# A streaming-encoder layer in fp32: the opening of the input projection rebuilt around four weight lists and a first block in halves

## The chip, the cores and the metric

One core of a Trainium2 chip runs the whole layer. The time is the device time of one launch in microseconds (us). TensorE (PE in the profile) multiplies, and its weight loads (PEld) are instructions of their own; VectorE is DVE, ScalarE is ACT, GpSimd is POOL, and SyncE (SP) issues most DMAs. ACT issues some DMAs too.

## The reference

```python
h = layer_norm(x, in_ln_g, in_ln_b)                 # x (1, 2048, 1024) float32
proj = h @ w_in                                     # 1792 columns: q 512, k 128, v 128, u 1024
q, k, v, u = split(proj)
q, k = partial_rotary(q, positions), partial_rotary(k, positions)
attn = swa_gqa_with_sinks(q, k, v, sinks)           # chunks of 64, window of 2 chunks
a, gate = split(u)
conv = silu(layer_norm(causal_depthwise_conv(a * sigmoid(gate), conv_w, conv_b)))   # 31 taps, 512 channels
h = layer_norm(ALPHA * h + concat(attn, conv) @ w_o)
h = layer_norm(ALPHA * h + conv_gated_mlp(h))       # up 1024 -> 5632, conv of 3, gelu gate, down
```

## The kernel before, in words

The program is one block with hand-written semaphores. Each engine has its own list of instructions in a fixed order, and no planner moves anything. Three stages follow each other on TensorE: the input projection (`phase_project`), attention with the output projection (the first part of `phase_rest`), and the gated MLP. The change touches the first stage only.

**Lists.** The 1792 columns of `w_in` are 14 lists of 128 columns: `a` 0 to 3 and `gate` 0 to 3 (the two halves of u), and `qkv` 0 to 5 (0 to 3 are q, 4 is k, 5 is v). `STREAM` (L66) gives their order. The 2048 tokens are four blocks of 512 (`BLK`), each of four rows (row tiles) of 128 tokens. Every fp32 product is made of three fp32r matmuls per 128 input channels (L254: high by high, high by low, low by high), so a list takes 24 matmuls of 512 columns for one block. ACT makes a list's high part (`weights_hi`, L302), POOL its low part (`weights_lo`, L455).

**Opening.** The first `OPEN` = 3 lists are multiplied block by block while the blocks are still being normalised. For one block: DVE (three rows) and ACT (one row, `moments`, L309 to L316) take mean and variance; DVE adds eps (L524), ACT takes the square root (`block_root`, L306), DVE refines the reciprocal (L117 to L121); DVE subtracts the mean and multiplies by the gain (`scale`, L542), and then by rstd and adds the bias (`shift`, L552). The last row goes over ACT (`norm_last`, L323), DVE and POOL (`shift_last`, L460) instead. TensorE turns each row (`transposes`, L658, eight at a time), ACT writes the turned high part (`hi_of`, L328) and DVE the low part (`lo_of`, L557). TensorE's order puts the transposes of block n among the products of block n-1, at the steps of `AHEAD` (a step is three matmuls). Ahead of the first product TensorE runs dummy transposes (`keep_busy`, L682). `take_a`, `take_gate`, `take_q` are the ACT instructions that read a finished product out of PSUM. `take_gate` uses Sigmoid and `block_root` uses Sqrt, each with its table.

**Stream.** Then the other lists run one after the other over all four blocks, in four PSUM banks (`lists`). All the while the four depthwise convolutions (one per `a`/`gate` pair) run beside them: the even taps on DVE (L627 to L648), the odd taps as products on ACT (`tap_products`, L411) and sums on POOL (`tap_sums`, L492). DVE starts when the opening's last product is done (`pad_ok`, L478 to L479). The odd taps of convolutions 0 to 2 are spread over the `a` and `gate` lists of the next pair, those of convolution 3 over two of the q lists (`take_qkv`, L421). A finished convolution is stored by ACT (`store_conv`, L426 to L429) after the list that `CONV_DONE` names.

**Seam to attention.** The last list (v) is issued by `phase_rest`, interleaved with the first tile of attention. The order there is fixed: TensorE waits for `con_ld`, `pads_ok` and `sink_ok`, then runs `means(first)` (L2420), which waits for `conv_sum_ok`, then `scores(first)` (L2430), and only then the products of the last list. SP's order ahead of it is

```python
sp.wait_ge(head.conv_ok, CT + 1)                 # the fourth convolution is out
load_trig(...)                                   # eight DMAs, L1110
sp.wait_ge(head.conv_free, 16 * (CT + 2))        # ... and stored in DRAM
...                                              # identity, ones, gains, sinks: L1226 to L1229
load_conv(Tile(0, 0)); load_conv(Tile(0, 1))     # L1218
stored(NB * 4)                                   # the k list's first block is in DRAM
load_qk(Tile(0, 0))                              # L1186, L1187, turned halves L1117, L1118
```

and POOL then makes, in this order, the rotated k and q (L1414 to L1451) and the sum of the convolutions (`sum_conv`, L1458 and L1461), on which `means(first)` waits.

## Time and profile before

| what | value |
|---|---|
| median of three runs | 1901.73 us (1900.45 to 1901.87) |
| the profiled execution, first to last instruction (its own time is known by this span alone) | 1897.6 us |
| TensorE busy | 1859.7 us (98%), 8632 matmuls |
| DVE, ACT, POOL busy | 1515.5, 959.7 and 894.1 us (80%, 51%, 47%) |
| mean granted TensorE clock | 0.997 of 2.4 GHz |

The profile is one execution. TensorE's busy time runs from a matmul's start to its modelled end, and matmuls overlap, so the distance between the starts of matmuls is what an amount of work costs, and the idle time in brackets is what a wait costs. For an engine off TensorE's path, idle time is no loss in itself; what counts is when its result is ready and when TensorE reaches the instruction that needs it.

### The profile page before, as it was taken

To read this page: it belongs to the slowest core of one execution; us is meant where nothing else is said; L and a number is where in the kernel's file an instruction comes from. 1 tells how busy PE (TensorE), PEld (TensorE's weight loads), DVE (VectorE), ACT (ScalarE), POOL (GpSimd) and SP (SyncE) were. 2 spreads that over 40 slices of the span, in tenths; PEclk is the share of its full clock that TensorE was granted. 3 is DMA by queue.
4 is the path that set the end of the run, shared out by engine and by line. 5 is a ranking of instruction groups with operands and counts; after the bars stand their busy time and mean duration, and the time that the engine had idled before them with its cause. 6 is when DMAs were issued, how large, how long until landed. Compare 5 with 4: busy or idle time off the path is not lost.

```text
span 1897.6 us, 27021 instructions
## 1 busy us (share of the span) xinstructions
PE 1859.7 (98%) x8632; PEld 1526.1 (80%) x8632; DVE 1515.5 (80%) x1926; ACT 959.7 (51%) x1503; POOL 894.1 (47%) x666
## 2 busy tenths in 40 slices
PE   8999999999999799999999999999999999999998
PEld 7788888777777688888888778888888788888886
DVE  8777994799998887888888988878787755776787
ACT  4555662777778544444445544444444432232453
POOL 2169994266675354345445544444442875430000
PEclk9999999999999999999999999999999999999999
DMA  7411123644563423333334333232324644587554
GB/s 279 175 44 44 44 83 123 207 132 142 172 207 116 144 106 130 130 116 105 122 138 172 118 116 111 99 111 94 106 104 157 189 153 142 163 265 246 183 170 145
DMA packets 201829, 265.80 MB, mean 140 GB/s; under 512 B 12320, under 2 KB 131360, under 8 KB 200480
## 3 DMA queue, kind: packets, MB, share of 16 engines
q1 hardware_dynamic: 188096, 229.32, 36.7%
q10 hardware_dynamic: 13664, 35.66, 5.1%
q8 instruction: 32, 0.52, 0.1%
q14 instruction: 37, 0.30, 0.1%
HBM read 177.18 MB, written 87.75 MB: 140 GB/s over the span
## 4 chain that ended last, share of the span: by engine, by line
PE 72%; DVE 11%; issue 5%; ACT 4%; DMA 4%; POOL 3%; SPq 1%; DVEq 0%; POOLq 0%; ACTq 0%
PE u_mm L2408 35%; PE d_y L2837 21%; PE a_mm L254 14%; DMA u_w_raw<-w_up 2%; ACT m_ce L1781 1%; PE m_y L2457 1%; ACT m_tps L1773 1%; DVE m_stat L2192 1%; DVE m_top L2236 1%; DVE m_den L2249 1%; DVE u_forms L1962 1%; DVE u_w_lo L1953 1%; PE a_acc L658 1%; DMA d_wd_raw<-w_down 1%; ACT m_probT L1828 1%
## 5 line engine op out<-in xcount | busy, mean ns | idle before, releaser
L2408 PE MATMUL u_mm<-u_forms,u_w_hi 128*128 128x512 f32 x2464 | 761.1, 390 | 8.7 <-DVE u_forms L1962 3.4
L2408 PEld LDWEIGHTS u_mm<-u_forms,u_w_hi 128*128 128x128 f32 x2464 | 462.2, 188 | 108.8 <-issue 11.0
L2408 PE MATMUL u_mm<-u_forms,u_w_lo 128*128 128x512 f32 x1232 | 479.9, 390 | 0.0
L2837 PE MATMUL d_y<-d_wd,d_a_hi 128*128 128x512 f32 x1232 | 379.4, 389 | 2.6 <-DVE d_a_lo L1054 2.0
L254 PE MATMUL a_mm<-a_hT,a_w_hi 128*128 128x512 f32 x896 | 278.1, 392 | 1.5 <-DVE a_hT L557 1.5
L2837 PEld LDWEIGHTS d_y<-d_wd,d_a_hi 128*128 128x128 f32 x1232 | 231.1, 188 | 51.3 <-DVE d_a_lo L1054 2.4
L2408 PEld LDWEIGHTS u_mm<-u_forms,u_w_lo 128*128 128x128 f32 x1232 | 231.5, 188 | 48.2
L2837 PE MATMUL d_y<-d_wd,d_a_lo 128*128 128x512 f32 x616 | 239.6, 389 | 0.0
L1993 DVE SCALAR_TENSOR_TENSOR u_y<-u_z,u_taps,u_y 128x1024 f32<-128x1024 f32 x176 | 222.6, 1287 | 10.4 <-DVE u_z L2007 3.2
L254 PEld LDWEIGHTS a_mm<-a_hT,a_w_hi 128*128 128x128 f32 x896 | 166.7, 188 | 37.0 <-DVE a_hT L557 3.0
L1363 POOL TENSOR_TENSOR u_w_sum<-u_w_raw 128x512 f32<-128x512 f32 x44 | 59.4, 1349 | 263.9 <-DMA u_w_raw<-w_up 258.2
L1953 DVE TENSOR_TENSOR u_w_lo<-u_w_raw,u_w_hi 128x512 fp32r<-128x512 f32 x132 | 145.3, 1102 | 38.8 <-ACT u_w_hi L1551 38.7
L254 PE MATMUL a_mm<-a_hT,a_w_lo 128*128 128x512 f32 x448 | 174.7, 390 | 0.0
L1038 ACT CAST d_a_hi<-d_a_raw 128x1408 fp32r<-128x1408 f32 x56 | 77.0, 1375 | 180.3 <-PE d_y L2837 175.4
L1551 ACT CAST u_w_hi<-u_w_sum 128x512 fp32r<-128x512 f32 x176 | 105.9, 621 | 95.8 <-PE u_mm L2408 41.1
L1373 POOL TENSOR_TENSOR u_w_sum<-u_w_raw,u_w_sum 128x512 f32<-128x512 f32 x44 | 62.3, 1416 | 180.8 <-DVE u_w_lo L1953 180.8
L2457 PE MATMUL m_y<-m_wo,m_mix_hi 128*128 128x512 f32 x512 | 141.9, 402 | 1.6 <-ACT m_mix_hi L1746 1.4
L492 POOL TENSOR_TENSOR a_gb<-a_gb,a_spare 128x512 f32<-128x512 f32 x112 | 130.1, 1206 | 24.3 <-ACT a_spare L411 24.3
L1953 DVE TENSOR_TENSOR u_w_lo<-u_w_sum,u_w_hi 128x512 fp32r<-128x512 f32 x176 | 129.6, 750 | 12.7 <-ACT u_w_hi L1551 11.4
L1054 DVE TENSOR_TENSOR d_a_lo<-d_a_raw,d_a_hi 128x1408 fp32r<-128x1408 f32 x56 | 103.6, 1850 | 40.0 <-ACT d_a_hi L1038 39.8
L2837 PEld LDWEIGHTS d_y<-d_wd,d_a_lo 128*128 128x128 f32 x616 | 115.7, 188 | 24.1
L1604 ACT ACTIVATE u_gy<-u_y 128x1024 f32<-128x1024 f32 x44 | 45.2, 1028 | 153.9 <-DVE u_y L1993 153.9
(250 smaller groups left out, 2944.8 us busy)
## 6 DMA issues: line engine op xcount, KB each, us to landing
u_w_raw<-w_up SPq DMA_DIRECT2D x44, 1024.0 KB, 5.2
d_a_raw<-gated_scr SPq DMA_DIRECT2D x56, 704.0 KB, 5.3
gated_scr<-u_s SPq DMA_DIRECT2D x88, 256.0 KB, 2.0
...
a_xs<-x SPq DMA_DIRECT2D x16, 512.0 KB, 5.7
m_h_in<-h_scr SPq DMA_DIRECT2D x16, 512.0 KB, 3.9
h_scr<-m_r SPq DMA_DIRECT2D x16, 512.0 KB, 4.7
```

The source lines that it names most:

```text
L254: last = nc.tensor.matmul(mm[bank][:], w[:, k, :], hT[n][:, part, k, :], start=(k == 0 and w is hi and part == HI_PART), stop=(k == KT - 1 ...
L492: nc.gpsimd.tensor_tensor(p, p, prod[:, i % 2, 0:size], ALU.add).then_inc(part_ok, 1)
L1038: nc.scalar.copy(a_hi[:, u % 2, :, :], a_raw[:, u % 2, :, :]).then_inc(ahi_ok, 1)
L1054: nc.vector.tensor_tensor(a_lo[:, u % 2, :, :], a_raw[:, u % 2, :, :], a_hi[:, u % 2, :, :].bitcast(F32), ALU.subtract).then_inc(alo_ok, 1)
L1363: nc.gpsimd.tensor_tensor(w_sum[:, 0, :, :], a21, raw_of(Q4), ALU.add).then_inc(sum_ok, 1)
L1373: nc.gpsimd.tensor_tensor(w_sum[:, 0, :, :], raw_of(Q2), w_sum[:, 1, :, :], ALU.subtract).then_inc(sum_ok, 1)
L1551: nc.scalar.copy(w_hi[:, s, :, :], left_of(s)).then_inc(whi_ok, 1)
L1953: nc.vector.tensor_tensor(w_lo[:, s, :, :], left_of(s), w_hi[:, s, :, :].bitcast(F32), ALU.subtract).then_inc(wlo_ok, 1)
L1993: v = nc.vector.scalar_tensor_tensor(out=y[:, m, :], in0=z[:, m, k:k + SPAN], scalar=tap(st, m, k), in1=y[:, m, :], op0=ALU.mult, op1=ALU.add)
L2408: last = nc.tensor.matmul(mm[BANK[s]][:], w[:, s, k, :], forms[:, POS[s], part, k, :], start=(s in FRESH and k == 0 and w is w_hi and part ...
L2457: m = nc.tensor.matmul(ym[:, at], a[:, c.slot, k, :], wo_part(part, k)[:, at], start=opens, stop=closes)
L2837: m = nc.tensor.matmul(dy[u % BANKS][:], a[:, u % 2, k, :], wd[:, ph % 2, k, part, :], start=(k == 0 and a is a_hi and part == HI_PART), s ...
```

## The change

The order of the lists moves `qkv` 1 up: four lists (`a` 0, `gate` 0, `qkv` 0, `qkv` 1) are in the opening. The fourth gets its own high and low tiles (`w4_hi`, `w4_lo`) and takes its raw data in the first list's raw tile. The first block is normalised in two pairs of rows, each with its own square root, all shifts of it on DVE, ACT taking the moments of row 2. Its products are made for 256 tokens at a time (`half_sweeps`): all four lists for rows 0 and 1, then all four for rows 2 and 3, with the transposes of its rows 2 and 3 and of block 1's four rows in between (`IN_HALVES`). SP issues the loads in the order in which the pairs need them, the identity goes to ACT's queue. After the opening nine lists are left instead of ten; the odd taps of convolution 3 stay on the first two q lists behind the last `gate` (now `qkv` 2 and 3), and its store stays behind `qkv` 3. `phase_rest` is not touched.

```diff
-STREAM = [("a", 0), ("gate", 0), ("qkv", 0)] + [(_kind, _j) for _j in range(1, CT) for _kind in ("a", "gate")]
-STREAM += [("qkv", _j) for _j in range(1, QT)]
-OPEN = 3
+STREAM = [("a", 0), ("gate", 0), ("qkv", 0), ("qkv", 1)] + [(_kind, _j) for _j in range(1, CT) for _kind in ("a", "gate")]
+STREAM += [("qkv", _j) for _j in range(2, QT)]
+OPEN = 4
...
+        w4_hi, w4_lo = sb("a_w4_hi", [P, KT, P], F32R), sb("a_w4_lo", [P, KT, P], F32R)
...
-        CONV_DONE = [("a", 2), ("a", 3), ("qkv", 1), ("qkv", 3)]
+        CONV_DONE = [("a", 2), ("a", 3), ("qkv", 2), ("qkv", 3)]
...
-        BY_ACT, BY_DVE = 1, (0, 2, 3)
+        ACT_ROW = (2, 1, 1, 1)
...
+        def slot_of(i):
+            return i if i < 2 else (i + 1) % 2
...
-        def product(hi, lo, n, k, bank):
+            return (w_ld[i], 16) if i < 2 else (w_ld[slot_of(i)], 16 * ((i - 3) // 2 + 2))
+        def product(hi, lo, n, k, bank, cols=slice(0, BLK)):
             for w, part in ((hi, HI_PART), (hi, LO_PART), (lo, HI_PART)):
-                last = nc.tensor.matmul(mm[bank][:], w[:, k, :], hT[n][:, part, k, :],
+                last = nc.tensor.matmul(mm[bank][:, cols], w[:, k, :], hT[n][:, part, k, cols],
...
-            sp.dma_start(ident[:], con[:, CON_ID:CON_ID + P]).then_inc(con_ld, 16)
-            for r in range(RB):
-                sp.dma_start(xs[:, r, :], x[bass.ts(r, P), :]).then_inc(x_ld[r], 16)
-            sp.dma_start(g_bc, row_to_all(ln_g)).then_inc(g_ld, 16)
-            sp.dma_start(b_bc, row_to_all(ln_b)).then_inc(b_ld, 16)
...
-            for i in range(OPEN):
-                load_list(i)
+            first_row(0)
+            first_row(1)
+            sp.dma_start(g_bc, row_to_all(ln_g)).then_inc(g_ld, 16)
+            sp.dma_start(b_bc, row_to_all(ln_b)).then_inc(b_ld, 16)
+            load_list(0)
+            first_row(2)
+            first_row(3)
+            load_list(1)
+            load_list(2)
+            reload(0, 0)
+            reload(0, 1)
+            store(0, 0)
+            store(0, 1)
+            sp.wait_ge(wlo_ok, 1)
+            load_list(3)
             sp.dma_start(taps[:], par[:, PAR_TAPS:PAR_TAPS + CT * TAPS].rearrange("p (c t) -> p c t", c=CT)).then_inc(pos_ld, 16)
             sp.dma_start(cbias[:], par[:, PAR_CB:PAR_CB + CT]).then_inc(pos_ld, 16)
-            for n in range(NB - 1):
+            reload(0, 2)
+            reload(0, 3)
+            store(0, 2)
+            store(0, 3)
+            for n in range(1, NB - 1):
                 reload(n, 0)
                 for r in range(1, RB):
                     reload(n, r)
                     store(n, r - 1)
                 store(n, RB - 1)
-            for i in range(OPEN, OPEN + 2):
-                sp.wait_ge(wlo_ok, i - OPEN + 1)
-                load_list(i)
+            sp.wait_ge(wlo_ok, 2)
+            load_list(4)
+            sp.wait_ge(wlo_ok, 4)
+            load_list(5)
             for r in range(RB):
                 store(NB - 1, r)
-            for i in range(OPEN + 2, len(STREAM)):
+            for i in range(6, len(STREAM)):
...
+            def take_early_q(n, j):
+                e = OPEN * n + 2 + j
+                act.wait_ge(mm_ok, e + 1)
+                act.wait_ge(q_st[j], 16 * (n + 1))
+                nc.scalar.copy(q_out[:, j, :], mm[2 + j][:]).then_inc(mm_free, 1)
+                act.wait_ge(mm_free, e + 1)
+                act.dma_start(qkv_scr[j, :, bass.ts(n, BLK)], q_out[:, j, :]).then_inc(q_st[j], 16)
+            act.dma_start(ident[:], con[:, CON_ID:CON_ID + P]).then_inc(con_ld, 16)
...
-            moments(0)
-            block_root(0)
-            norm_last(0)
+            take_root(1, 0, 2)
             hi_of(0, 0)
             weights_hi(0)
             hi_of(0, 1)
             weights_hi(1)
+            moments(0)
+            take_root(2, 2, RB)
+            weights_hi(2)
+            weights_hi(3)
             hi_of(0, 2)
             hi_of(0, 3)
             moments(1)
-            weights_hi(2)
-            for n in range(1, NB):
-                e = OPEN * (n - 1)
-                block_root(n)
-                norm_last(n)
-                take_a(e, 0, n - 1, 1)
-                hi_of(n, 0)
-                hi_of(n, 1)
-                take_gate(e + 1, n - 1, 2)
-                hi_of(n, 2)
-                hi_of(n, 3)
-                if n < NB - 1:
-                    moments(n + 1)
-                take_q(e + 2, n - 1, 3)
-                store_q(e + 2, n - 1)
-            e = OPEN * (NB - 1)
-            take_a(e, 0, NB - 1, 1)
-            weights_hi(3)
-            take_gate(e + 1, NB - 1, 2)
+            take_root(3, 0, RB)
+            nc.scalar.preload_act_table(ACT.Sigmoid)
+            norm_last(1)
+            take_a(0, 0, 0, 0)
+            take_gate(1, 0, 1)
+            hi_of(1, 0)
+            take_early_q(0, 0)
+            hi_of(1, 1)
+            moments(2)
+            hi_of(1, 2)
+            take_early_q(0, 1)
+            hi_of(1, 3)
+            take_root(4, 0, RB)
+            take_a(OPEN, 0, 1, 0)
+            norm_last(2)
+            take_gate(OPEN + 1, 1, 1)
+            hi_of(2, 0)
+            hi_of(2, 1)
+            hi_of(2, 2)
+            take_early_q(1, 0)
+            hi_of(2, 3)
+            moments(3)
+            take_early_q(1, 1)
+            take_root(5, 0, RB)
+            norm_last(3)
+            take_a(2 * OPEN, 0, 2, 0)
+            hi_of(3, 0)
+            hi_of(3, 1)
+            take_gate(2 * OPEN + 1, 2, 1)
+            hi_of(3, 2)
+            hi_of(3, 3)
+            take_early_q(2, 0)
+            take_early_q(2, 1)
+            take_a(3 * OPEN, 0, 3, 0)
+            take_gate(3 * OPEN + 1, 3, 1)
             weights_hi(4)
-            take_q(e + 2, NB - 1, 3)
-            store_q(e + 2, NB - 1)
+            take_early_q(3, 0)
+            weights_hi(5)
+            take_early_q(3, 1)
...
-                    if 1 <= j < 3:
-                        tap_products(CT - 1, NB * (j - 1) + n)
+                    if j < 4:
+                        tap_products(CT - 1, NB * (j - 2) + n)
...
-            pool.wait_ge(b_ld, 16)
-            shift_last(0)
             for i in range(OPEN):
                 weights_lo(i)
             for n in range(1, NB):
                 shift_last(n)
                 gate(OPEN * (n - 1) + 1, 0, n - 1)
-            weights_lo(3)
             gate(OPEN * (NB - 1) + 1, 0, NB - 1)
             weights_lo(4)
+            weights_lo(5)
...
+            def roots(count, first, last):
+                at = slice(first, last)
+                nc.vector.tensor_scalar(veps[:, at], mv[:, at, 1], EPS, None, ALU.add).then_inc(veps_ok, 1)
+                dve.wait_ge(root_ok, count)
+                chain.inc(nc.vector.reciprocal(inv[:, at], root[:, at]))
+                dve.wait_ge(veps_ok, count)
+                refine_rstd(nc, chain, rstd[:, at], veps[:, at], inv[:, at], tmp[:, at])
+                chain.wait()
...
-            for r in BY_DVE:
-                stats(0, r)
-            block_stats(0)
+            for r in range(HALF_ROWS):
+                dve.wait_ge(x_ld[r], 16)
+                half_stats(0, r, 0)
+                half_stats(0, r, 1)
+            chain.wait()
+            for r in range(HALF_ROWS):
+                aggregate(r)
+            chain.wait()
+            roots(1, 0, HALF_ROWS)
             dve.wait_ge(g_ld, 16)
-            rows(0)
+            for r in range(HALF_ROWS):
+                scale(0, r)
+                shift(0, r)
+            lo_of(0, 0)
+            dve.wait_ge(x_ld[3], 16)
+            half_stats(0, 3, 0)
+            lo_of(0, 1)
+            half_stats(0, 3, 1)
+            chain.wait()
+            aggregate(3)
+            chain.wait()
+            dve.wait_ge(moment_ok, 3)
+            roots(2, HALF_ROWS, RB)
+            assert chain.n == OPENING
+            for r in range(HALF_ROWS, RB):
+                scale(0, r)
+                shift(0, r)
             stats(1, 0)
             lo_of(0, 2)
+            stats(1, 2)
...
+            def half_sweeps(first, last):
+                for at in range(first, last):
+                    half, step = divmod(at, OPEN * KT)
+                    i, k = divmod(step, KT)
+                    if step == 0:
+                        pe.wait_ge(lo_ok, 2 * half + 2)
+                    if half == 0 and k == 0:
+                        pe.wait_ge(wlo_ok, i + 1)
+                    m = product(list_hi(i), list_lo(i), 0, k, i, slice(half * (BLK // 2), (half + 1) * (BLK // 2)))
+                    if half == 1 and k == KT - 1:
+                        m.then_inc(mm_ok, 1)
...
-            AHEAD = {1: (14, 17, 19, 21), 2: (12, 15, 18, 21), 3: (12, 15, 18, 21)}
+            IN_HALVES = ((0, 2, 17), (0, 3, 25), (1, 0, ALL + 18), (1, 1, ALL + 25), (1, 2, 2 * ALL), (1, 3, 2 * ALL))
+            AHEAD = {2: (16, 20, 23, 27), 3: (8, 13, 16, 21)}
...
-            with pe.Fori(0, 9) as _:
+            with pe.Fori(0, 8) as _:
                 keep_busy(8)
-            for r, count in enumerate((8, 16, 0, 16)):
-                transposes(0, r)
-                keep_busy(count)
-            for n in range(1, NB):
+            transposes(0, 0)
+            keep_busy(16)
+            transposes(0, 1)
+            keep_busy(16)
+            done = 0
+            for n, r, at in IN_HALVES:
+                half_sweeps(done, at)
+                transposes(n, r)
+                done = at
+            for n in range(2, NB):
...
-            with pe.Fori(0, (len(STREAM) - OPEN) // 2) as q:
-                lists(2 * q + OPEN, 0)
-                lists(2 * q + (OPEN + 1), 1)
+            lists(OPEN, 1)
+            with pe.Fori(0, (LAST - OPEN - 1) // 2) as q:
+                lists(2 * q + (OPEN + 1), 0)
+                lists(2 * q + (OPEN + 2), 1)
...
-    nc = bacc.Bacc("TRN2", target_bir_lowering=False, num_devices=1)
+    nc = bacc.Bacc("TRN2", target_bir_lowering=False, num_devices=1, dynamic_dma_scratch_size=512)
```

`stats`, `block_stats`, `scale`, `shift`, `row_ready` and `row_read` change only in which row and which count they wait for; `take_root` is `block_root` for a range of rows.

## Rows read from the trace of the kernel before

**Rows 1.** The page, busy time of TensorE over the whole span.

```profile
PE 1859.7 (98%) x8632; PEld 1526.1 (80%) x8632; DVE 1515.5 (80%) x1926; ACT 959.7 (51%) x1503; POOL 894.1 (47%) x666
```

**Rows 2.** Busy time of each engine (and instructions), PEclk, DMA share, GB/s, by stretch.

```profile
12.93:16.34 3.41, 0.00 (x1) 0.00 (x1) 3.41 (x4) 1.04 (x1) 0.00 (x0) 1.00 1.04 392
17.40:20.60 3.20, 3.20 (x17) 3.19 (x16) 3.20 (x4) 1.97 (x2) 0.00 (x0) 0.50 0.76 289
27.05:106.10 79.05, 77.70 (x384) 63.30 (x385) 56.75 (x88) 37.93 (x49) 19.77 (x11) 1.00 0.45 165
106.10:323.90 217.80, 217.80 (x962) 180.34 (x961) 175.46 (x150) 116.10 (x174) 171.00 (x147) 1.00 0.19 67
```

**Rows 3.** Timeline, 0 to 28 us: start, duration, instruction, [idle before <-releaser].

```profile
5.13 1.29 DVE L516 BATCH_NORM_STATS2 a_stat<-a_xs 128x6 f32<-128x512 f32 x2 [5.13 <-DMA a_xs<-x]
5.52 0.67 SPq L268 DMA_DIRECT2D a_q_out<-w_in  x1
...
6.72 1.06 ACT L311 ACTIVATE a_spare<-a_xs 128x1024 f32<-128x1024 f32 x1 [4.67 <-DMA a_xs<-x]
...
9.19 0.18 ACT L315 ACTIVATION_READ_ACCUMULATOR a_spare<-a_xs,a_mean_part 128x1 f32 x1
9.52 1.29 DVE L516 BATCH_NORM_STATS2 a_stat<-a_xs 128x6 f32<-128x512 f32 x2 [0.16 <-DMA a_xs<-x]
...
12.62 2.47 DVE L542 SCALAR_TENSOR_TENSOR a_h_rows<-a_xs,a_mv,a_gb 128x1024 f32<-128x1024 f32 x2
...
23.49 4.74 POOL L455 TENSOR_TENSOR a_w_lo<-a_w_raw,a_w_hi 128x1024 fp32r<-128x1024 f32 x2
...
24.55 2.44 DVE L557 TENSOR_TENSOR a_hT<-a_acc,a_hT 128x1024 fp32r<-128x1024 f32 x2
...
27.05 0.73 PE L254 MATMUL a_mm<-a_hT,a_w_hi 128*128 128x512 f32 x2 [0.62 <-DVE a_hT L557]
```

**Rows 4.** DMA issues up to 13 us: KB each, us from issue to landing.

```profile
a_q_out<-w_in SPq DMA_DIRECT2D x1, 512.0 KB, 11.2
```

**Rows 5.** Timeline, blocks 1 and 2 of the opening (TensorE, ACT, DVE).

```profile
48.37 0.73 PE L254 MATMUL a_mm<-a_hT,a_w_hi 128*128 128x512 f32 x2 [0.33 <-DVE a_hT L557]
...
69.02 0.73 PE L254 MATMUL a_mm<-a_hT,a_w_hi 128*128 128x512 f32 x2 [0.27 <-DVE a_hT L557]
...
50.47 1.28 ACT L306 ACT_TABLE_LOAD   x1 [0.44 <-ACT a_q_out L346]
...
55.34 1.28 DVE L552 SCALAR_TENSOR_TENSOR a_h_rows<-a_h_rows,a_vs,a_gb 128x1024 f32<-128x1024 f32 x1
```

**Rows 6.** Weight loads by shape (busy, mean ns | idle), and a timeline row of narrow matmuls.

```profile
L254 PEld LDWEIGHTS a_mm<-a_hT,a_w_hi 128*128 128x128 f32 x896 | 166.7, 188 | 37.0 <-DVE a_hT L557 3.0
...
L2430 PEld LDWEIGHTS m_score<-m_kr,m_qr 64*128 64x128 f32 x256 | 15.5, 187 | 5.6 <-issue 5.4
...
324.24 1.16 PE L2430 MATMUL m_score<-m_kr,m_qr 64*128 64x128 f32 x16
```

**Rows 7.** Timeline, end of the opening to the first tile of attention, by engine.

```profile
106.53 0.12 POOL L479 MEMSET a_glu<- 128x30 f32 x1 [1.49 <-PE a_mm L254]
...
158.30 1.23 DVE L643 TENSOR_TENSOR a_xs<-a_acc,a_gb 128x1024 f32 x1 [11.54 <-POOL a_gb L492]
...
294.76 1.22 DVE L648 TENSOR_TENSOR a_xs<-a_xs,a_acc 128x1024 f32 x1
...
298.01 1.31 SPq L1110 DMA_DIRECT2D m_sin<-trig_scr  x4
...
303.71 0.34 ACTq L429 DMA_DIRECT2D conv_scr<-a_xs  x1
308.12 0.36 SPq L1226 DMA_DIRECT2D m_ident<-con  x1
...
321.81 0.46 POOL L1461 TENSOR_TENSOR m_conv_sum<-m_conv_pair 128x128 f32<-128x128 f32 x1
323.93 0.39 PE L2420 MATMUL m_aux<-m_conv_sum,m_ones 128*128 128x128 f32 x2
```

89 lines of the change are left out of this document (46 added, 43 removed).

## Prediction, made blind

> **What bounds the kernel now.** I read the page first: TensorE is busy 98% of the span and DVE 80% [rows 1], so time is lost only where TensorE waits, or where it starts late. Then the stretches: TensorE does its first real product at 27.05, idles 79.05 - 77.70 = 1.35 us from there to 106.10, and not at all from 106.10 to 323.90 [rows 2, 3]. That last stretch is ten lists (the stream's ten before the v list), 21.78 us each; 962 matmuls make one per 0.227 us, so a step of three is 0.68 us. The opening is a late start, the stream is solid. So I followed two questions: how early can the first product be, and who is late when the ten lists become nine.
>
> Blocks 1 and 2 begin their products at 48.37 and 69.02 [rows 5]: 20.65 us for 24 steps (16.35) and four groups of transposes with their small waits, so about 1.0 us for one group of transposes.
>
> **The first product.** SP issues x's rows ahead of everything. Row 0 of x lands at 5.13, the third list at 5.52 + 11.2 = 16.7 [rows 3, 4]: eight transfers of 512 KB later, 1.45 us each. In the new order, with the identity's issue (I take 0.4 us) gone to ACT's queue, row 0 lands at 4.7, row 1 at 6.2, the bias at 9.1, list 0 at 10.5, row 3 at 13.4 and list 2 at 16.3.
> - DVE: statistics of row 1 until 7.6. From the end of the last statistics to the first scale it took 12.62 - 10.81 = 1.81 us before [rows 3]; with two rows and no `nmr` about 1.6. Scale 1.25 and shift 1.28 each [rows 3, 5]: row 0 ready at 11.8, row 1 at 14.3.
> - TensorE turns them at 11.8 and 14.6. It has dummies until then, so the idle 3.41 us of before [rows 2] is gone.
> - ACT: a pass over 1024 columns takes it 1.06 [rows 3]. High half of row 0, list 0's high part, high half of row 1 at 15.7 to 16.7. POOL: list 0's low part takes 2.37 [rows 3], ready at 17.5. DVE: low half of row 1 (1.22 [rows 3]) at 16.7 to 17.9.
> The first product comes at 17.9 in place of 27.05: **-9.1 us**.
>
> **What it pays for that, in the opening.**
> - Two groups of transposes that lay before the first product now lie among the products: +2.0.
> - 96 matmuls of 512 columns become 192 of 256. No 256-column fp32r matmul is in the trace. Upper bound: one per weight load of 0.188 us. Lower bound: half of 0.227, 0.114. Nearest row: the narrow matmuls of the scores are 16 in 1.16 us, at most 0.073 us each for 128 columns with the last one's run-out in it, though each has a load of 187 ns [rows 6]; so the load doesn't set the distance there, and 256 columns take at most 0.146. I take 0.12, near the lower end: 192 x 0.12 - 96 x 0.227 = +1.3 (from 0.0 to +14.3).
> - Waits. List 2's low part: ACT makes its high part only after the moments of row 2, 2.65 us from 6.72 to 9.37 before [rows 3]; started at 17.7 they end at 20.3, the square root follows, the high part at 21.9, the low at 24.3. TensorE is at that list after 16 steps of 0.36, at 23.7: +0.6. List 3 has its raw data at about 23 (issued after list 0's low part, behind four row transfers), its low part at 26.7, and is needed at about 28: hidden.
> - Block 1's last rows. After the transposes of row 3 TensorE has no step of block 0 left (before, three). At that point, about 47.5, ACT has the moments of block 2 (2.65) and the reading and store of an early q list ahead of the high half of row 3, and DVE two more statistics. By my walk DVE ends the low half at 51.6: +4.1. TensorE stood 3.41 us before, and its clock was 0.50 for 3.20 us of the work behind it [rows 2]; 4.1 us idle should do the same, +1.6.
> - Block 3's first row. The square root now stands behind the reading of block 1's last q list (about 0.2 of latency and, from ACT's 1.06 for 1024 columns, 0.6 for 512) and its store (the 0.44 in brackets at the table load); from the table load's start at 50.47 to the end of the first shift at 56.62 it is 6.15 [rows 5]. In all 7.3 us. TensorE is there after 8 steps, 5.4: +1.9.
> - The 1.35 us of waits before [rows 2] are mostly replaced: -1.3.
> Sum of the opening: -9.1 + 2.0 + 1.3 + 0.6 + 4.1 + 1.6 + 1.9 - 1.3 = **+1.1 us**. Block 0's other waits hold with some tenths to spare, block 2's rows by about 2.
>
> At the halves a rule can be weighed. The load of 188 ns plus 512 columns would not fit in the 0.227 us of the stream [rows 2, 6], so the load is hidden. The Trainium skill (TensorE: Matmul & The Clock Gate, "The mechanism") says that a weight load overlaps a running matmul only when its row group differs, and "LDWEIGHTS (loading the stationary operand)" gives columns / 1.2, 107 ns for 128. By that rule 96 more loads would cost an estimated 10.2 us more, an outcome next to rival 2. The trace disagrees with it: all these loads are of all rows, and run beside the matmuls.
>
> **What moves: the seam to attention.** This part the change does not speak of. Everything from the end of the opening (106.5, where POOL clears the pad and DVE starts the convolutions [rows 7]) is paced by DVE, ACT and POOL, and hangs on that end alone: the fourth convolution is out at 294.76 + 1.22 = 295.98, 189.5 us later. TensorE comes to `means(first)` at 323.93, ten lists after it; in the new kernel nine lists after it. I count in times of before from the end of the opening: TensorE arrives at 323.93 - 21.78 = 302.15. The convolutions do not shorten: convolutions 0 to 2 have their odd taps in the same lists, and the fourth has them again in the first two q lists.
> - Before, the store of the fourth convolution was issued at 303.71 (ACT, behind the third q list), the identity's load at 308.12 waited for it (4.41), and the sum of the convolutions was ready at 321.81 + 0.46 = 322.27, 14.15 after that; 1.66 us before TensorE came [rows 7].
> - Now the store stands behind the second q list, whose odd taps the convolution itself needs; so ACT waits there already, and the store goes at 296.1, as soon as the convolution is out. The identity loads at 300.5 (SP's trigonometric loads ahead of it are issued by 299.32 [rows 7], so they don't bind). These 14.15 us are SP issuing DMAs one after the other, a landing, the rotation and the sums on POOL: none of them gets shorter. Ready at 314.65.
> - TensorE stands 314.65 - 302.15 = **+12.5 us**. Nothing is queued that it could do: `means(first)` and `scores(first)` stand ahead of the v list in its order. Bounds: with a store so quick that SP's trigonometric loads bind, 11.4; with the store's 4.41 and the 14.15 a tenth longer, 14.4.
> - After it the clock: as at the start, 3.20 us at 0.50 [rows 2]: +1.6.
> Sum of the seam: +12.5 + 1.6 = **+14.1 us**.
>
> Total: 1897.6 + 1.1 + 14.1 = 1912.8 for the span; the median of before lies 4.1 us above the profiled span, so **1916.9 us**, 0.8% slower.
>
> **Rivals.**
> 1. *The seam holds, no slower than before.* One mechanism: the fourth convolution is out early enough. It must be out 12.5 us sooner after the opening, at 177 us in place of 189.5; below 8 us of that the kernel is slower. For it: DVE stands 11.54 us for POOL in the first convolution alone [rows 7], so its own work would allow it if ACT and POOL went faster. Against: POOL's sums of it wait for TensorE's first two lists in any case, and no instruction of convolutions 0 to 2 moves. Price nil: 1901.7 + 1.1 = 1902.8; if the wait at block 1 is absent too (5.7 with its clock), 1897.1.
> 2. *The load bounds the halves*: one matmul per 0.188. 192 x 0.068 = 13.1 us more; of it the 0.6 for list 2, 1.8 of block 1's wait and its clock (1.6) come back: +9.1, 1926.0.
> 3. *The opening gains what it is meant to*, as ACT and DVE are ahead of my walk: no 4.1 and no 1.6 at block 1, and no 1.9 at block 3. 1916.9 - 7.6 = 1909.3, still slower.
> 4. *The first product is not earlier than about 22*, as the loads share the bandwidth otherwise than I lay them out: +4 of which the later waits give back 1: 1920.
>
> **How the numbers follow.** Forecast with rival 4 as its upper side: 0.63 (its own range 1911 to 1921). Rival 3: 0.14. Rival 2: 0.06. Rival 1: 0.17, of which 0.10 at about 1903 and 0.07 at 1897 and below. Range 1902 to 1922: it leaves out rival 2 and the faster end of rival 1. Within 0.2% (3.8 us, about what a measurement of this kernel can tell from no change) lies the 0.10 of rival 1, with 0.01 from the tails; faster 0.08; slower 0.81.
>
> **What the profile of the changed kernel would show.** First 256-column product near 18, not 27. Their distance: 0.12. TensorE idle about 4 us before block 1's first 512-column product, at the transposes of block 3's first row about 2. From the end of the opening to the fourth convolution's end again 189 to 190 us. Most of all, one idle of 11 to 14 us on TensorE just ahead of `means(first)` (L2420), ended by POOL's sum of the convolutions, with a granted clock of 0.5 for about 3 us after it. If TensorE goes through the seam without a stop, the forecast is wrong in its main step; if the stop is there and the total is still below 1908, my walk through the opening is wrong.

## The result, and the profile after

The kernel after takes 1918.27 us (median of four runs, 1917.01 to 1920.5), the one before 1901.32 in the runs beside it. The ratio is 1.0093, 95% interval 1.0079 to 1.0107: 0.9% slower, 17 us. The profiled execution has a span of 1918.7 us, 21.1 more than that of before; its own time, 1920.5, was the longest of its four runs, so the traces show about 4 us more difference than the medians.

First the waits of TensorE in the first 400 us of the kernel after (columns: what waited and for whom, us in total, times, the longest).

```profile
PE m_aux L2529 <- POOL m_conv_sum L1570: 13.7, 1, 13.7
PE a_mm L784 <- DMA a_ident<-con: 5.0, 1, 5.0
PE a_mm L266 <- DVE a_hT L626: 4.9, 3, 3.9
PE a_acc L749 <- DVE a_xs L621: 1.8, 1, 1.8
...
PE a_mm L266 <- POOL a_w_lo L510: 1.1, 1, 1.1
...
PE a_acc L749 <- DVE a_h_rows L621: 0.5, 1, 0.5
```

The first line is new: TensorE went through this place at 323.93 without a stop [rows 7], and now stands 13.7 us ahead of the means for POOL's sum of the convolutions. The 3.4 us in front of the transposes of the first row [rows 2] are gone; 3.9 at block 1 and 1.8 at block 3's first row have come.

The opening in the timeline of the same kernel (start, duration, engine, line, and in brackets the idle before it and what ended it):

```profile
19.36 0.51 PE L266 MATMUL a_mm<-a_hT,a_w_hi 128*128 128x256 f32 x2 [0.61 <-DVE a_hT L626]
19.70 0.28 PE L266 MATMUL a_mm<-a_hT,a_w_lo 128*128 128x256 f32 x1
19.82 0.40 PE L266 MATMUL a_mm<-a_hT,a_w_hi 128*128 128x256 f32 x2
20.06 0.28 PE L266 MATMUL a_mm<-a_hT,a_w_lo 128*128 128x256 f32 x1
...
56.14 1.22 PE L266 MATMUL a_mm<-a_hT,a_w_hi 128*128 128x512 f32 x2 [3.87 <-DVE a_hT L626]
```

The first product is at 19.36 where it was at 27.05 [rows 3], and the half products follow each other 0.12 us apart (three from 19.70 to 20.06 and so on). Yet the opening ends later: POOL clears the pad at 134.3, and with one list more in it (21.78 us) the old one would have ended at 106.5 + 21.8 = 128.3 [rows 7]. So it costs 6.0 us in place of saving any.

The seam in the timeline of the kernel after:

```profile
323.74 0.34 ACTq L484 DMA_DIRECT2D conv_scr<-a_xs  x1
...
329.09 0.36 SPq L1335 DMA_DIRECT2D m_ident<-con  x1
...
338.52 1.53 POOL L1523 TENSOR_TENSOR m_qk_cos<-m_qk_in,m_cos 128x640 f32<-128x640 f32 x1 [10.43 <-DMA m_qk_in<-qkv_scr]
...
343.13 0.45 POOL L1570 TENSOR_TENSOR m_conv_sum<-m_conv_pair 128x128 f32<-128x128 f32 x1
...
343.73 0.77 PE L2529 MATMUL m_aux<-m_conv_sum,m_ones 128*128 128x128 f32 x2 [13.69 <-POOL m_conv_sum L1570]
344.42 2.08 PE L2539 MATMUL m_score<-m_kr,m_qr 64*128 64x128 f32 x16
```

The fourth convolution is out at 323.7 (its store is issued there), 189.4 us after the end of the opening (189.5 before), and the sum of the convolutions is done at 343.58, 19.9 us behind it. The 16 scores take 2.08 us where they took 1.16 [rows 6]. The windows say why (columns: stretch and length; busy time and count of TensorE, its weight loads, DVE, ACT and POOL; granted clock; DMA share; GB/s):

```profile
28.60:31.40 2.80, 2.80 (x15) 2.80 (x15) 2.76 (x2) 1.02 (x1) 1.17 (x1) 0.50 0.00 0
343.70:349.10 5.40, 5.37 (x24) 4.43 (x25) 2.33 (x6) 0.44 (x1) 1.55 (x1) 0.50 0.56 110
349.10:354.80 5.70, 5.64 (x25) 4.32 (x24) 2.59 (x8) 1.69 (x6) 2.53 (x5) 1.00 0.29 55
```

After the idle 13.7 us the engine runs at its lower level, 0.50 (1.2 GHz), for 5.4 us, which costs 2.7. It does so for 2.8 us after the short waits around 27 us too, but that cost nothing at block 1, as the table of the opening further down shows.

Where the 21.1 us of the span lie, read from the starts of four operations in each trace (POOL's clearing of the pad, which ends the opening; the first mean; the first product of the MLP's up projection; the first of its down projection):

```
                     opening end   means   MLP 1st   MLP 2nd    span
before                  106.5      323.9    608.6    1467.0    1897.6
after                   134.3      343.7    631.3    1489.9    1918.7
after - before     +6.0 (+21.8)    +19.8    +22.7     +22.9     +21.1
```

The difference is complete before the MLP: 6.0 of the opening, 13.7 of the seam, about 2.9 of the attention that begins at the lower clock. The 1.6 us less from the start of the MLP to the end are within what the traces differ by there in any case: that part takes 1287.4 us in after, 1289.0 in before, 1289.0 in E7 and 1291.4 in E2 (the experiments are told below), none of which changes it.

### The profile page after: what moved, and what is told of

It reads as the page before. It is cut to its first block, busy times and chain, and to the rows that moved or that the text cites. A ratio compares the mean times of both kernels' runs of the same rounds, so it can differ in the third digit from the quotient of the medians.

```text
span 1918.7 us, 27175 instructions
## 1 busy us (share of the span) xinstructions
PE 1866.2 (97%) x8712; PEld 1536.4 (80%) x8712; DVE 1519.3 (79%) x1931; ACT 958.9 (50%) x1503; POOL 895.0 (47%) x665
## 4 chain that ended last, share of the span: by engine, by line
PE 63%; DVE 11%; issue 11%; POOL 5%; ACT 5%; DMA 3%; SPq 1%; DVEq 0%; POOLq 0%; ACTq 0%
PE u_mm L2517 35%; PE d_y L2946 20%; PE a_mm L266 5%; POOL a_gb L545 2%; DMA u_w_raw<-w_up 2%; PE m_y L2566 1%; ACT m_ce L1890 1%; ACT m_tps L1882 1%; DVE m_stat L2301 1%; DVE m_top L2345 1%; DVE m_den L2358 1%; DVE u_forms L2071 1%; DVE u_w_lo L2062 1%; PE a_acc L749 1%; ACT m_probT L1937 1%
## 5 line engine op out<-in xcount | busy, mean ns | idle before, releaser
L266 PE MATMUL a_mm<-a_hT,a_w_hi 128*128 128x512 f32 (+1 forms) x960 | 286.1, 382 | 6.0 <-DVE a_hT L626 4.9
L266 PEld LDWEIGHTS a_mm<-a_hT,a_w_hi 128*128 128x128 f32 x960 | 178.2, 192 | 39.7 <-DVE a_hT L626 5.6
L266 PE MATMUL a_mm<-a_hT,a_w_lo 128*128 128x512 f32 (+1 forms) x480 | 182.0, 379 | 0.0
```

The source lines that it names most:

```text
L266: last = nc.tensor.matmul(mm[bank][:, cols], w[:, k, :], hT[n][:, part, k, cols], start=(k == 0 and w is hi and part == HI_PART), stop=(k ...
```

## Experiments

**E0, the kernel after again**, as a control beside E4 to E6.

> The changed kernel again, beside the three that follow, so that they can be compared on one chip: 1917 to 1920.

Measured: 1920.60 us, ratio 1.0110 (1.0094 to 1.0127); in its trace the seam's wait is 13.5, the opening ends at 134.7, the MLP starts at 631.5. Between these two executions of one program the three starts move by some tenths, but the first product moves by 1.7 us (19.36 and 21.07), and the medians of the two sets of runs differ by over 2 us (1918.27 and 1920.60). Effects of 1 to 3 us are therefore read below from the traces. Each trace is one execution: over the six whose opening has the same instructions (after, E0, E1, E3, E7, E10) the opening ends between 133.7 and 134.9, so a difference under about 1 us there says nothing by itself.

**E1, DVE's part of the convolution shortened** (kernel after; part of the computation is left out):

```
-  OPS = 1 + 2 * ETAPS + 2
+  USED = ETAPS - 6
+  OPS = 1 + 2 * USED + 2
-  for k in range(1, ETAPS):
+  for k in range(1, USED):
```

> The changed kernel with the last 6 of the 15 pairs of DVE's tap instructions left out of every convolution (part of the computation is left out). Convolutions 0 to 2 end when POOL's sums do and should end as before; the fourth is DVE's alone and comes 12 x 1.19 = 14.3 us earlier. Seam theory (TensorE's wait ahead of means(first) is the fourth convolution's lateness carried through, one for one): the wait of 13.7 us vanishes, and with the clock's 1.6 the time falls by 14 to 16 us to about 1903. Rival (the wait has another cause, such as the k list's store or SP's queue of loads by itself): the wait shrinks by less than 5 us and the time stays above 1910.

Measured: 1918.82 us, ratio 1.0093 (1.0075 to 1.0110). The expectation missed, and showed something I had wrong: DVE isn't what paces the convolutions. Taking 12 operations of 1.19 us, 14.3 us, per convolution from it made the fourth come out only 3.0 us earlier (320.7 for 323.7; 2.6 counted from the end of the opening), because DVE then waits for POOL's odd taps. The waits of TensorE and one row of DVE in E1:

```profile
PE m_aux L2530 <- POOL m_conv_sum L1571: 11.2, 1, 11.2
...
317.10 1.23 DVE L735 TENSOR_TENSOR a_xs<-a_acc,a_gb 128x1024 f32 x1 [11.60 <-POOL a_gb L545]
```

The seam did get 2.5 us shorter, and the MLP started 2.4 us earlier.

**E2, the same in the kernel before**, where TensorE comes last at the seam.

> The same 6 pairs of tap instructions left out of the kernel before (part of the computation is left out), as a control. Seam theory: TensorE never waited there, so the fourth convolution's 14.3 us bring nothing: within 1 us of 1901.3. Rival (less DVE work makes the kernel faster by itself, through less contention or earlier buffers): faster by 3 us or more, and the gain of the other run would not be the seam's.

Measured: 1900.91 us, ratio 1.0002 (0.9991 to 1.0012); means at 324.1, span 1900.1. Nothing. In before the convolution has room (the sum is ready 1.66 us before TensorE comes [rows 7]) and is not on the path; in after it is. It is a weak control: here too the fourth convolution came out only 2.4 us earlier (293.5 for 296.0), not the 14.3 expected.

**E3, work put into the seam's wait** (kernel after, complete): two of the v list's four blocks ahead of the means.

```
+  head.products(pe, 0, 0, KT)
+  head.products(pe, 1, 0, KT)
   pe.wait_ge(con_ld, 16 * 5)
   ...
   means(first)
   scores(first)
-  head.products(pe, 0, 0, KT)
-  head.products(pe, 1, 0, 2)
+  head.products(pe, 2, 0, KT)
```

> The changed kernel, all its work kept; TensorE runs the v list's blocks 0 and 1 ahead of means(first) and scores(first), and blocks 2 and 3 between the steps of the first tile. Seam theory: TensorE arrives 10.9 us later at means(first), so 2 to 3 us of its wait are left and the clock doesn't fall; about 2 us more may come back as waits in the first tile, whose softmax has less to hide behind. Time 1904 to 1907. Rival (the wait follows TensorE, because what it waits for needs the v list or its buffers): the wait stays above 10 us and the time above 1915.

Measured: 1914.74 us, ratio 1.0075 (1.0059 to 1.0092): 3.5 us less than after by the medians, with intervals that overlap (1.0079 to 1.0107 for after); in the trace the MLP starts 9.0 us earlier and the span is 7.6 shorter. That is less than the 10.9 by which the wait fell, and the time missed the 1904 to 1907 expected. The waits of TensorE in E3:

```profile
PE m_aux L2529 <- POOL m_conv_sum L1570: 2.8, 1, 2.8
PE m_aux L2547 <- DVE m_prob L2353: 1.8, 1, 1.8
```

The wait in front of the means fell by 10.9 as it should, but with half of the v list used up there, the attention's own steps lack cover: 1.8 us for DVE's probabilities are new. The clock fell as well, though it was not expected to: it was 0.52 from 343.6 to 347.1, just behind the means. The seam's wait is real and fillable, and what one fills it with is missing elsewhere.

**E4, the low parts of lists 2 and 3 on DVE in place of POOL** (kernel after, complete). Its reason is a pair of rows of after that I had not foreseen:

```profile
23.07 3.39 POOL L510 TENSOR_TENSOR a_w_lo<-a_q_out,a_w_hi 128x1024 fp32r<-128x1024 f32 x1 [1.60 <-ACT a_w_hi L329]
26.43 3.34 POOL L510 TENSOR_TENSOR a_w_lo<-a_w_raw,a_w_hi 128x1024 fp32r<-128x1024 f32 x1
...
24.27 3.28 DVE L621 SCALAR_TENSOR_TENSOR a_h_rows<-a_h_rows,a_vs,a_gb 128x1024 f32<-128x1024 f32 x1
27.47 3.38 DVE L611 SCALAR_TENSOR_TENSOR a_h_rows<-a_xs,a_mv,a_gb 128x1024 f32<-128x1024 f32 x1
```

Alone, POOL's subtraction takes 2.37 us and DVE's scale or shift some 1.25 to 1.28 [rows 3, 5]. Here each waits for the other.

```
-  for i in range(OPEN):
+  for i in range(2):
       weights_lo(i)                  # POOL
   ...
   scale(0, 2)                        # DVE
+  list_low(2)
   shift(0, 2)
+  list_low(3)
```

> The changed kernel with the low parts of lists 2 and 3 made by DVE, after the scale of row 2 and after its shift, and not by POOL. Theory (DVE's and POOL's instructions on two SBUF operands each hinder one another when they run together; the shift of row 2 took 3.28 us in place of 1.28 and the scale of row 3 3.38, POOL's two 3.39 and 3.34 in place of 2.37): the four DVE instructions on rows 2 and 3 take 1.28 each again, the list's low parts 1.2, row 3 is ready about 1.5 us earlier though DVE has 2.4 us more to do, TensorE's 1.14 us wait for list 2 goes; first product for block 1 (512 columns) 1 to 2 us earlier, time 1 to 2 us lower. Rival (DMA traffic slowed them): they stay at 3.3 us, row 3 is 2.4 us later, the time 2 us higher.

Measured: 1918.98 us, ratio 1.0096 (1.0079 to 1.0113), between the two runs of after and not to be told from them. The trace shows the mechanism:

```profile
25.16 1.22 DVE L668 TENSOR_TENSOR a_w_lo<-a_q_out,a_w_hi 128x1024 fp32r<-128x1024 f32 x1
26.30 1.28 DVE L622 SCALAR_TENSOR_TENSOR a_h_rows<-a_h_rows,a_vs,a_gb 128x1024 f32<-128x1024 f32 x1
27.49 1.22 DVE L668 TENSOR_TENSOR a_w_lo<-a_w_raw,a_w_hi 128x1024 fp32r<-128x1024 f32 x1
28.63 1.27 DVE L612 SCALAR_TENSOR_TENSOR a_h_rows<-a_xs,a_mv,a_gb 128x1024 f32<-128x1024 f32 x1
```

All at their own length. DVE's four steps for rows 2 and 3 went from 22.95 to 32.17 in after, 9.2 us; here they go from 23.96 to 31.22, 7.3 us, though both of POOL's subtractions lie among them. The 1.1 us for list 2 are gone, and block 1's products follow the first product after 34.8 us, where it is 36.8 in after and in every other trace in which DVE and POOL still meet and block 1's order is the same. The opening ends at 133.1 (134.3 and 134.7 in the two traces of after).

**E5, 48 dummy transposes in place of 64** ahead of the first row.

```
-  with pe.Fori(0, 8) as _:
+  with pe.Fori(0, 6) as _:
```

> The changed kernel with 48 dummy transposes ahead in place of 64. Theory (the identity lands at 4.99 and the dummies end 1.7 us after row 0 is ready, so they hold up everything behind): transposes of row 0 at about 11.7 in place of 13.34, first product at about 17.9 in place of 19.36; most of that is given back, as rows 2 and 3 of block 0 are paced by DVE: time 0 to 1.5 us lower. Rival (they are hidden): no difference at the first product.

Measured: 1919.63 us, ratio 1.0101 (1.0084 to 1.0118), by the medians not to be told from after. By the trace the first product comes at 18.77 instead of 19.36 (17.9 was expected), and the opening ends at 133.5. The 48 dummies took 8.06 us and the 64 of after 8.51. But the same 64 take a different time in each trace, up to 10.11 in E0:

```profile
5.11 10.11 PE L784 MATMUL a_mm<-a_ident 128*128 128x128 f32 x64 [5.11 <-DMA a_ident<-con]
```

In every trace with this opening, E9's included, the first product comes 5.85 or 5.86 us after the last of these dummies, so it is they that set it: 19.36 to 21.18 with 64 (nine traces), 18.77 and 18.46 with 48 (E5 and E9). They still end behind the first row (at 12.91 in E5, where the row was ready at 12.1), since they can only begin when the identity lands, at 4.85 here and 4.99 in after.

**E6, 32 dummy transposes in block 1's wait** of 3.9 us.

```
       transposes(n, r)
       done = at
+  pe.wait_ge(mm_free, 1)
+  keep_busy(32)
   for n in range(2, NB):
```

> The changed kernel with 32 dummy transposes in TensorE's wait of 3.87 us ahead of block 1's products. Theory (TensorE's clock falls to half behind an idle of this length, at 0.50 for 3.36 us and more): they fit in the wait, the granted clock stays at full speed in the stretch behind it, and the time is 1.6 us lower. Rival (the clock falls for another reason): the clock is 0.50 in that stretch all the same and the time equal.

Measured: 1919.30 us, ratio 1.0109 (1.0092 to 1.0125). By the trace the opening ends at 131.7 and the MLP starts at 628.6, 2.6 to 3.1 earlier than in the two traces of after. The stretches of E6, then of after, then of E0:

```profile
52.27:56.14 3.87, 3.78 (x35) 3.54 (x33) 3.30 (x4) 3.31 (x4) 0.00 (x0) 1.00 0.98 393
56.14:59.50 3.36, 3.06 (x13) 2.55 (x14) 2.81 (x13) 0.20 (x1) 0.00 (x0) 1.00 0.08 28
```

```profile
56.14:59.50 3.36, 3.36 (x8) 2.69 (x9) 2.81 (x12) 0.21 (x1) 0.00 (x0) 0.50 0.01 3
56.14:62.10 5.96, 5.96 (x14) 4.72 (x15) 5.41 (x14) 0.21 (x1) 0.00 (x0) 0.50 0.12 34
```

```profile
57.86:58.90 1.04, 1.04 (x4) 0.86 (x5) 1.04 (x2) 0.00 (x0) 0.00 (x0) 1.00 0.09 35
58.96:62.30 3.34, 3.34 (x9) 2.57 (x8) 2.79 (x12) 0.20 (x1) 0.00 (x0) 0.50 0.00 0
```

The clock after the wait is 1.00 in E6. In after, block 1's products run at 0.50 for their first 6.0 us, which costs 3.0. In E0, the same program with the same wait of 3.87 us, they run for a microsecond at 1.00 and then for some 3.3 at 0.50, which costs 1.7. So one idle stretch of 3.9 us costs, beside itself, 1.6 to 3.0 us of clock, and which of it comes differs between executions of one program.

**E7, the convolution released earlier** (kernel after, complete). DVE waited for the pad of the second GLU buffer (the products of `a` and the sigmoid of `gate`), cleared at 134.3, before it began the first convolution, which doesn't read it; the last gate is done at 125. And the odd taps stand ahead of the reading of `a` out of PSUM and of the gate, in seven sweeps of eight (a sweep is one list over one block).

```
-  dve.wait_ge(pad_ok, 1)
   dve.wait_ge(ctaps_ok, 3)
   ...
+  tap_products(j - 1, n)             # ScalarE; the gate's likewise
   take_a(NB * i + n, j % 2, n, n)
-  tap_products(j - 1, n)
   ...
-  range(at * OTAPS * NP // 8, ...)
+  range(min(at, 7) * OTAPS * NP // 7, ...)
```

> The changed kernel, complete, with two changes around the convolution. VectorE no longer waits for the padding of the second GLU buffer before the first convolution, which does not read it (the second convolution's GLU comes after it on GpSimd), so it can start when the last gate of the opening is done, at 125.0 instead of 135.0. And the odd taps' products (ScalarE) and sums (GpSimd) stand ahead of the eviction and the gate of their sweep, and are spread over 7 sweeps of 8, so that the 11.5 us that VectorE waits for them at the end of the first convolution do not stay at the same time of the clock. Expected: the sums of the first convolution end about two sweeps of 5.9 us earlier, all three later convolutions move by 11 to 12 us, the sum of the convolution's output stands at 331-332 instead of 343.1, the wait in front of the means falls from 13.7 to 1-3 us, time 1905-1909. Rival 1 (the pacer is GpSimd with ScalarE): the wait of VectorE for the sums grows by as much as it starts earlier and the time stays at 1914-1918. Rival 2 (evictions behind the taps hold up TensorE's banks): TensorE reaches the means later than 330 by several us, and the time is not under 1914.

Measured: 1911.96 us, ratio 1.0053 (1.0039 to 1.0067): 6.3 us under after, its interval clear of after's. Three rows of E7:

```profile
PE m_aux L2528 <- POOL m_conv_sum L1569: 4.0, 1, 4.0
...
124.97 3.03 DVE L717 TENSOR_TENSOR a_gb<-a_glu 128x1039 f32 x1 [15.51 <-POOL a_glu L520]
...
177.53 1.23 DVE L733 TENSOR_TENSOR a_xs<-a_acc,a_gb 128x1024 f32 x1 [11.26 <-POOL a_gb L545]
```

The first convolution starts 10.0 us earlier and its last operations stand at 177.5 instead of 186.0; the wait in front of the means falls by 9.7, the MLP starts 9.3 earlier, the span is 7.7 shorter. That is a little less than the 11 to 12 expected, and the time missed 1905 to 1909, as DVE still waits 11.3 for POOL's sums, now because these fill POOL. No wait of TensorE between 120 and 330 came of it, so its second rival is out. No run has one of the two changes without the other, so their shares are open.

**E8, the order in blocks 1 and 2 mended** (kernel after, complete):

```
   take_early_q(0, 0)                 # ScalarE
   hi_of(1, 1)
-  moments(2)
   hi_of(1, 2)
-  take_early_q(0, 1)
   hi_of(1, 3)
+  moments(2)
+  take_early_q(0, 1)
   take_root(4, 0, RB)
   ...
   moments(3)
-  take_early_q(1, 1)
   take_root(5, 0, RB)
+  take_early_q(1, 1)
```

and on DVE the low half of row 3 of block 1 ahead of the statistics of block 2.

> The changed kernel, complete, with the order of block 1 and 2 in the opening mended: ScalarE copies the transposed rows 2 and 3 of block 1 ahead of block 2's moments and of the early q list, VectorE takes the low part of row 3 of block 1 ahead of the statistics of block 2's row 2, and block 3's root stands ahead of the last early q list of block 1. Expected: the wait of TensorE in front of block 1's products, 3.9 us, falls to about 1.4; if the clock's half level behind it was the idle time's doing, that stretch is then at or nearer to the full level as in E6; opening ends at 129-132 instead of 134.3, seam and end follow one for one: 1913-1916. Rival (block 2's rows come late instead, since ScalarE's moments and VectorE's statistics are pushed behind): the wait in front of block 2's transposes grows by what block 1's loses and the opening ends at 133-135, time 1917-1919.

Measured: 1917.71 us, ratio 1.0086 (1.0071 to 1.0100), by the medians not to be told from after (1.0079 to 1.0107). Its waits:

```profile
PE m_aux L2532 <- POOL m_conv_sum L1573: 13.6, 1, 13.6
PE a_mm L266 <- DVE a_hT L626: 3.6, 3, 2.6
PE a_acc L752 <- DVE a_xs L621: 1.0, 1, 1.0
```

Block 1's wait fell from 3.9 to 2.6 (not 1.4), block 3's from 1.8 to 1.0, the opening ends at 131.2, and the seam's wait keeps its length: opening and convolution shift together, as the prediction had it. The median lies in the range that I had given the rival (1917 to 1919), the opening's end in the one of the theory (129 to 132), and no wait at block 2 came in place of block 1's. The MLP starts 2.9 us earlier; of the 3.0 of the opening, 2.1 are the two waits, and the rest is chiefly the clock, which in this trace was at 0.50 for less of block 1's products than in that of after.

**E10, both sides of the convolution shortened** (kernel after; part of the computation is left out): E1's edit, and 9 of 15 odd taps on ACT and POOL.

```
+  ODD = OTAPS - 6
-  for i in range(at * OTAPS * NP // 8, (at + 1) * OTAPS * NP // 8):
+  for i in range(at * ODD * NP // 8, (at + 1) * ODD * NP // 8):
```

> The changed kernel with a shorter convolution on every engine that shares it: VectorE leaves out the last 6 of its 15 pairs of tap operations of each list, and ScalarE's products and GpSimd's sums leave out 6 of the 15 odd taps (the convolution's output is incomplete). E1 left out VectorE's alone and GpSimd's sums took over as the pacer, so the seam lost only 2.5 us of its 13.7. Theory (the seam is a plain wait and is worth what it lasts): with both shortened the 13.7 us wait in front of the means is gone, the means start at 343.7 - 13.7 = 330.0 us or up to 2 us earlier, and the time falls from 1918.3 to 1903-1906. Rival 1 (the seam's time is given back in the attention, whose lists and loads then come late): the wait is gone and the time stays above 1911. Rival 2 (the seam waits for a load, not for the convolution): a wait of over 8 us in front of the means stays.

Measured: 1913.04 us, ratio 1.0058 (1.0044 to 1.0073). The wait fell to 7.3 and did not vanish, so none of the three outcomes came whole. Rows of TensorE's, DVE's and (from 140 to 325 us) ACT's waits in E10:

```profile
PE m_aux L2531 <- POOL m_conv_sum L1572: 7.3, 1, 7.3
...
DVE a_xs L736 <- POOL a_gb L546: 65.7, 4, 22.9
...
ACT a_sig L364 <- PE a_mm L267: 34.7, 11, 3.6
ACT a_glu L359 <- PE a_mm L267: 27.6, 8, 3.6
ACT a_q_out L373 <- PE a_mm L267: 21.9, 9, 3.6
...
ACT a_spare L467 <- POOL a_gb L546: 6.9, 8, 1.0
```

and ACT's in after, over the same stretch:

```profile
ACT a_spare L466 <- POOL a_gb L545: 49.5, 73, 3.4
...
ACT a_glu L358 <- PE a_mm L266: 7.4, 4, 3.0
```

DVE stands 65.7 us in its four convolutions for the odd taps, though these are 40% fewer. In after ACT waits for POOL's sums (49.5 us), so the odd side runs at POOL's rate; in E10 it waits for TensorE (34.7 + 27.6 + 21.9 = 84.2), since the odd taps are dealt out over eight sweeps and come with the last of them however few they are. So behind DVE's work stands POOL's, and behind POOL's stand TensorE's own lists, each only a few us under the other: counted from the end of the opening the fourth convolution comes out after 189.5 us in after, 186.9 in E1, 182.6 in E10. I had the first of the three alone in mind for E1, and the first two for this run.

The four kernels that change the seam's wait, in us against after (the trace, and in the last column the medians):

```
             seam's wait   means start   MLP start    span   median
E1              -2.5          -2.9         -2.4       -1.7    +0.6
E10             -6.4          -5.8         -7.7       -6.9    -5.2
E7              -9.7         -10.1         -9.3       -7.7    -6.3
E3             -10.9         -0.6          -9.0       -7.6    -3.5
```

(E3's means start no earlier since work stands ahead of them.) Up to the MLP a microsecond of the seam is worth 0.8 to 1.2, and in the span 0.7 to 1.1. By the medians it is less, 0.3 to 0.8, and nothing for E1, whose 2.5 us are within what two medians differ by.

The opening in the same way (TensorE's first product, from there to block 1's first product, and from there to the clearing of the pad, in us):

```
                    first product   to block 1   to the end
after                   19.36          36.8         78.1
E0                      21.07          36.8         76.9
E1, E3, E7, E10     20.05 to 21.18     36.8     76.8 to 76.9
E5                      18.77          36.8         78.0
E6                      19.64          36.8         75.2
E4                      20.37          34.8         77.9
E8                      19.67          35.6         76.0
```

In the second column it makes no difference whether the clock fell at list 2 (after, E1, E5, E6) or not (E0, E3, E7, E10): in the latter TensorE waits 0.7 and 0.6 us longer for the rows of DVE instead, 0.68 in front of the transposes of row 3 and 1.04 (0.40 in after) in front of the second half's products. DVE's rows 2 and 3 of block 0 pace this stretch, and only E4, where DVE and POOL no longer meet, and E8, with block 1's order mended, shorten it. The third column is E6's 75.2, with no clock lost, plus 1.6 or plus 2.7 to 2.9 of clock (E8's is shorter by the 0.8 us at block 3).

**E9, all of it together** (complete): E7, E8, E4 and E5, 24 dummy transposes as in E6, and one block of the v list ahead of the means.

> The changed kernel, complete, with all that paid in the runs before put together: the early convolution of E7, the order of E8, the low parts of lists 2 and 3 on VectorE as in E4, 48 dummies ahead of the first transposes instead of 64 (E5), 24 dummy transposes in what is left of block 1's wait (E6), and the first of the last list's four blocks ahead of the means, which fills about 5 of the microseconds that are left of the seam's wait (as E3 did with two). If the costs found are what separates the two kernels and they add up: the end of the opening goes from 134.3 to 127-130, the wait of 4.0 us that E7 left in front of the means goes to under 1, the means (5.5 us later in the order by the block moved ahead) start at 327-331, the first product of the MLP at 608-614, time 1897-1903, that is the kernel before within 0.2% or a little under it. Rival (the gains overlap, since the parts of the opening stand in one chain and the convolution then again ends last): the wait in front of the means stays at 3 us or more and the time at 1904-1910.

Measured: 1898.85 us (1895.61 to 1901.13, 11 runs) against 1900.91 of before on the same chip: ratio 0.9982, 95% interval 0.9971 to 0.9993. It is 0.2% faster than before, and by the two ratios 1.1% faster than after. What before would gain from the same mends no run shows. Its waits of TensorE, and the stretch of block 1:

```profile
PE a_mm L795 <- DMA a_ident<-con: 5.2, 1, 5.2
PE m_pv L2636 <- ACT m_probT L1950: 2.4, 2, 2.0
...
PE a_mm L266 <- DVE a_hT L627: 1.6, 2, 0.9
PE a_acc L760 <- DVE a_xs L622: 1.0, 1, 1.0
...
56.14:59.50 3.36, 3.36 (x17) 2.78 (x16) 3.31 (x5) 1.69 (x2) 0.00 (x0) 1.00 0.20 62
```

The line for the sum of the convolutions isn't there at all. The opening ends at 126.4 (before: 128.3 with its one list more), the means start at 327.5, the MLP at 608.6 as in before, the span is 1897.2.

## Why the prediction was right, and where it was not

Forecast 1916.9 us (1902 to 1922), measured 1918.27; slower, as given 0.81. The main step held, several terms did not, and part of the nearness is luck.

- **The seam, +12.5: right in place, mechanism and nearly in size.** 13.7, 13.5, 13.5 and 13.5 us (after, E0, E5, E6), ended by POOL's sum of the convolutions, as named. 189.5 us from the end of the opening to the fourth convolution held within 0.1. TensorE's arrival held too: 343.73 - 13.69 = 330.04, 195.8 us after that end, reckoned 323.93 - 106.5 - 21.78 = 195.65. The 1.2 us that were missing lie between the convolution's end and the sum: 19.9 where I had 18.7. The store went out at once, as forecast, but the identity's load came 5.4 after the convolution (4.5 forecast) and the sum 14.5 after that load (14.15).
- **What paces the convolutions** I put down to DVE, ACT and POOL together, and against rival 1 I held that POOL's sums wait for TensorE's first two lists. E1, E7 and E10 bear that out. Rival 1 did not come, but E7 got 8.8 us of the 12.5 it asked for (fourth convolution out at 314.5, 180.7 us after the end of the opening at 133.9) with the order of TensorE's lists untouched.
- **The clock behind the seam, +1.6: too small.** 5.4 us at 0.50, so 2.7. I took the 3.20 us after the old idle [rows 2] as fixed, and it isn't: 5.0 us behind the wait of 13.5 in E0. Nor does it follow the length of the idle: in E7, behind a wait of 4.0 us, TensorE worked 6.65 us at 0.50.
- **The first product, 17.9: missed, 19.36.** The rows were as reckoned (row 0 ready at 11.7, by 11.8 forecast), but TensorE had not finished its dummies: the identity landed at 4.99, not at 2.80. I counted the move of its issue to ACT's queue as a gain of 0.4 us on SP and looked at nothing else; it landed 2.2 us later than before, and the first product came 1.5 later than reckoned. Its dummies then set the time, in this trace and in the others (E5); with 48 of them it was 18.77. Identity and rows were issued at 0.76 both now, the identity by ACT and the rows by SP; before, SP issued the identity first, at 0.76, and the rows from 1.21. Whether the queue or the rows beside it made it late is open.
- **The halves, 0.12: right.** 0.12 us each to the hundredth. Rival 2 with its weight load as bound is out, and the 188-ns loads are hidden beside 256 columns too. The section that the prediction cites against this (the Trainium skill, TensorE: Matmul & The Clock Gate, "The mechanism") also lets a load be pulled ahead when it goes to the background weight buffer. The prediction took the sentence on row groups alone; the trace agrees with the section read whole, as loads of all rows run beside matmuls of 0.12 us here.
- **List 2, +0.6: 1.1. Rows 2 and 3 of block 0, "with some tenths to spare": missed.** List 2's low part took 3.39 in place of 2.37, because DVE and POOL hindered each other, and for the same reason DVE's shift of row 2 took 3.28 and its scale of row 3 3.38 in place of 1.28 each. So TensorE waited 0.5 and 0.4 us for these rows as well, and the products of block 1 came 36.8 us after the first product; the working has 51.6 - 17.9 = 33.7. E4, without the collision, gives back 2.0 of these 3.1 us.
- **Block 1's wait, +4.1: 3.9. Its clock, +1.6: 3.0 in after's trace, 1.7 in E0's** (E6). **Block 3's first row, +1.9: 1.8.** The places and the causes are as told; E8, which changes just the order named there, took 1.3 and 0.8 from them.
- **The opening, +1.1: in truth +6.0.** Of the 4.9 us that were missing, 1.5 lie at the first product, 3.1 between it and block 1 (2.0 of them the collision of DVE and POOL by E4, the other 1.1 not placed), and 0.3 behind it, where 1.4 more of clock stand against about 1.0 that the rest took less than reckoned.
- **The sum.** In spans I forecast 1912.8 and the trace has 1918.7, 5.9 more: 4.9 opening, 1.2 seam, 1.1 clock, 0.3 in the attention, less 1.6 that the MLP took less than before (+22.7 at its start, +21.1 at the end), by chance as far as the traces show. To my span I added 4.1, the distance of the median of before from its profiled span; for after that distance is -0.4. Had that been so from the start, my figure would have been 1912.4, and 6 low. The side and the mechanism were right, the size was so by errors that cancel.
- **What decides.** Between after and E9 lie 19.4 us by the medians, 22.8 at the start of the MLP: 13.7 of the seam with 2.7 of its clock, and 7.8 of the opening, less 1.4 that E9's attention gives back; with a block of the v list gone from it, it waits 2.4 us for ACT where after waited 0.6, and its clock is at 0.50 for a stretch from 343.7. So in these runs the change's own idea, an early first product, paid only with the ends that it moved tied up again: by itself it spent its 7.7 us in new idles, in DVE's and POOL's collision and in the clock behind block 1, and gave the seam a list less to hide the convolution behind.
